# Decay selections on 128 rows, and a short convolution interleaved with a long one

### What does this kernel compute?

```python
u = a_half * jax.nn.sigmoid(b_half)
u = causal_depthwise_conv(u, conv_dw_w, conv_dw_b)          # 31 taps, 1024 channels
u = jax.nn.silu(layer_norm(u, conv_ln_w, conv_ln_b))
y_conv = u @ w_conv_out

xbc = jax.nn.silu(causal_depthwise_conv(xbc, ssm_conv_w, ssm_conv_b))   # 4 taps, 3072 channels
xs, bm, cm = jnp.split(xbc, [D_INNER, D_INNER + N_GROUPS * D_STATE], axis=-1)
...
def step(state, inp):
    xk, ak, bk, ck = inp
    acs = jnp.cumsum(ak, axis=1)
    seg = acs[:, :, None] - acs[:, None, :]
    decay = jnp.exp(jnp.where(causal, seg, -jnp.inf))
    cb = jnp.einsum("blgn,bsgn->blsg", ck, bk)
    y_diag = jnp.einsum("blsg,blsgj,bsgjp->blgjp", cb, decay, xk)
    y_off = jnp.einsum("blgn,bgjpn,blgj->blgjp", ck, state, jnp.exp(acs))
    ...
merged = jax.nn.sigmoid(g_conv) * y_conv + jax.nn.sigmoid(g_ssm) * y_ssm
```

### Which lines change?

The one-hot selections and the cumulated decays are 128 rows high instead of 64, with zeros in rows 64 to 127 (the identity's own zeros in `head_r`, a product with 0 in `acs_r`). On VectorE, each step of the short convolution (one tap of two channel tiles) is followed by one tap of the long convolution for two tiles. In the first group this goes on from tap 20. In the later ones the short convolution's first third moves ahead, between the second and the third head pair's results.

```diff
-                    mm(out[:, :], head_r[0:2 * NE, h:h + 1].broadcast_to([2 * NE, P]), acs_r[0:2 * NE, :], True, False)
+                    mm(out[:, :], head_r[:, h:h + 1].broadcast_to([P, P]), acs_r[:, :], True, False)
...
-                mm(out[:, :], two_heads_r[n % 2][0:2 * NE, :], acs_r[0:2 * NE, :]).then_inc(S("pair_acs_done"), 1)
+                mm(out[:, :], two_heads_r[n % 2][:, :], acs_r[:, :]).then_inc(S("pair_acs_done"), 1)
...
-                    pe.wait_ge(*at_count("later", 5))
+                    pe.wait_ge(*at_count("later", 6))
...
-                act.activation(two_heads_r[n % 2][0:2 * NE, :].rearrange("p (o a) -> p o a", o=2),
-                               head_r[0:2 * NE, 2 * n:2 * n + 2].bitcast(F32).rearrange("p (o a) -> p o a", a=1).broadcast_to([2 * NE, 2, 64]),
+                act.activation(two_heads_r[n % 2][:, :].rearrange("p (o a) -> p o a", o=2),
+                               head_r[:, 2 * n:2 * n + 2].bitcast(F32).rearrange("p (o a) -> p o a", a=1).broadcast_to([P, 2, 64]),
                                ACT.Copy).then_inc(S("two_heads"), 1)
...
-            def ssm_conv(g, two):
+            def ssm_conv(g, two, back):
+
                 if g >= 2 and two == 0:
                     dve.wait_ge(*at_count("group_sum_done", g - 1))
                 for tap in range(4):
...
                             dve.scalar_tensor_tensor(x, src, w, x, ALU.mult, ALU.add).then_inc(S("xbc_conv"), 1)
+                    taps(g, back + tap, min(back + tap + 1, TAPS))
...
-            dve.tensor_tensor(head_r[0:2 * NE, :], ident[0:2 * NE, 0:NE], ident[0:2 * NE, NE:2 * NE], ALU.add).then_inc(S("later"), 1)
+            dve.tensor_tensor(head_r[:, :], ident[:, 0:NE], ident[:, NE:2 * NE], ALU.add).then_inc(S("later"), 1)
+            dve.tensor_scalar(acs_r[2 * NE:P, :], constant("reset128", 0, T)[2 * NE:P, :], 0.0, None, ALU.mult).then_inc(S("later"), 1)
...
-            taps(0, 16, TAPS)
+            taps(0, 16, 20)
             for two in range(3):
-                ssm_conv(0, two)
+                ssm_conv(0, two, 20 + 4 * two)
...
-                taps(g + 1, 16, 20)
+                taps(g + 1, 16, 19)
                 weighted(g, 2)
                 diag_out(g, 1)
                 off_out(g, 2)
-                taps(g + 1, 20, 23)
+                ssm_conv(g + 1, 0, 19)
                 weighted(g, 3)
                 diag_out(g, 2)
                 off_out(g, 3)
                 if g:
                     group_out(g - 1)
-                taps(g + 1, 23, 26)
+                taps(g + 1, 23, 24)
                 diag_out(g, 3)
-                taps(g + 1, 26, TAPS)
-                for two in range(3):
-                    ssm_conv(g + 1, two)
+                ssm_conv(g + 1, 1, 24)
+                ssm_conv(g + 1, 2, 28)
```

More of the change, by code:

```diff
@@ L2369, in dve_mix2 @@
             dve.tensor_tensor(row_dtw[0:NE, :], row_tmp[0:NE, :], row_dt[0:NE, :], ALU.mult).then_inc(S("rows"), 1)
-            dve.wait_ge(*at_count("later", 4))
+            dve.wait_ge(*at_count("later", 5))
             dve.tensor_tensor(acs_r[NE:2 * NE, :], row_acs[0:NE, :], acs_r[0:NE, :].bitcast(F32), ALU.subtract).then_inc(S("later"), 1)
```

### What does the profiler show before the change?

How to read it: one execution, slowest core, us unless ns; L and a number is a source line. 1 busy time by engine, 2 the same in 40 slices (tenths; PEclk the granted TensorE clock), 3 DMA queues, 4 the chain that set the end, 5 groups by cost and what they waited for, 6 DMA issues and landing times. The chain is left out here.

```text
span 1964.0 us, 27613 instructions
## 1 busy us (share of the span) xinstructions
PE 1783.6 (91%) x10876; PEld 1287.4 (66%) x10876; DVE 990.5 (50%) x1366; ACT 553.5 (28%) x995; POOL 845.9 (43%) x408
## 2 busy tenths in 40 slices
PE   6999878998588875999989899999998999999997
PEld 4768658875233322688767677677776678888876
DVE  6586788452011112596868959566788232212101
ACT  3341462432222213423443424564000020010000
POOL 0421246340111110344242432424897667887874
PEclk8989999899799987999999999999999999999999
DMA  8821234415899997222122221213566223333331
GB/s 302 314 78 54 65 99 133 152 44 183 305 410 409 409 408 275 86 85 87 54 75 65 64 62 57 65 55 117 172 223 221 66 77 94 97 96 97 97 96 65
DMA packets 81758, 290.43 MB, mean 148 GB/s; under 512 B 11120, under 2 KB 11120, under 8 KB 81008
## 3 DMA queue, kind: packets, MB, share of 16 engines
q1 hardware_dynamic: 74880, 271.54, 39.9%
q10 hardware_dynamic: 2160, 8.91, 1.2%
q0 software_dynamic: 4608, 8.40, 1.1%
HBM read 282.25 MB, written 14.94 MB: 151 GB/s over the span
## 5 line engine op out<-in xcount | busy, mean ns | idle before, releaser
L2656 PE MATMUL bank<-arena 64*64 64x64 f32 (+4 forms) x1968 | 227.4, 375 | 53.1 <-ACT arena L1688 30.7
L2656 PE MATMUL bank<-h_lo,hi_ring 128*128 128x512 f32 x648 | 257.1, 397 | 0.0
L2599 POOL TENSOR_TENSOR lo_ring<-ring,hi_ring 128x1024 fp32r<-128x1024 f32 x52 | 145.4, 2799 | 247.3 <-ACT hi_ring L2593 247.3
L2656 PE MATMUL bank<-mix_h_hi,lo_ring 128*128 128x512 f32 x576 | 231.3, 401 | 0.0
L2656 PEld LDWEIGHTS bank<-arena 128*64 128x64 f32 (+2 forms) x1968 | 112.0, 154 | 152.7 <-issue 145.2
L2629 POOL TENSOR_TENSOR lo_ring<-ring,hi_ring 128x1024 fp32r<-128x1024 f32 x77 | 203.4, 2641 | 6.0
L2627 POOL TENSOR_TENSOR hi_ring<-ring,col 128x1024 fp32r<-128x1024 f32 x77 | 157.2, 2042 | 82.2 <-PE bank L2656 81.8
L2656 PE MATMUL bank<-mix_h_hi,hi_ring 128*128 128x512 f32 x416 | 168.1, 404 | 14.8 <-POOL lo_ring L2599 5.8
L2261 DVE SCALAR_TENSOR_TENSOR arena<-bank,col,arena 128x511 f32<-128x511 f32 (+14 forms) x240 | 156.6, 725 | 0.0
L2656 PEld LDWEIGHTS bank<-h_lo,hi_ring 128*128 128x128 f32 x648 | 123.3, 190 | 28.0
L2656 PE MATMUL bank<-ffn_h_hi,lo_ring 128*128 128x512 f32 x352 | 139.4, 396 | 0.0
(11 more groups left out here) (443 smaller groups left out, 3878.1 us busy)
## 6 DMA issues: line engine op xcount, KB each, us to landing
ring<-weights_dram SPq DMA_DIRECT2D x248, 512.0 KB, 3.6
arena<-weights_dram SPq DMA_DIRECT2D x150, 512.0 KB, 11.3
arena<-mod_weights_dram SPq DMA_DIRECT2D x54, 512.0 KB, 4.7
late<-mod_weights_dram SPq DMA_DIRECT2D x42, 512.0 KB, 3.6
arena<-y_dram ACTq DMA_DIRECT2D x8, 512.0 KB, 7.3
xT<-x_dram SPq DMA_DIRECT2D x2, 1024.0 KB, 7.6
xT<-x_dram SPq DMA_DIRECT2D x1, 2048.0 KB, 10.3
h_dram<-arena ACTq DMA_DIRECT2D x4, 512.0 KB, 8.3
```

Of the source, the lines that this page charges most:

```text
L2599: pool.tensor_tensor(ring_r[:, u % RING, :], ring[:, u % RING, :], hi_unit(u).bitcast(F32), ALU.subtract).then_inc(S("split"), 1)
L2656: return pe.matmul(out, lhsT, rhs, start=start, stop=stop, skip_group_check=True)
```

### What were the times without the change?

| what | value |
| --- | --- |
| median of 3 runs | 1967.15 us (1963.64 to 1971.7) |
| the profiled execution, its time | 1965.68 us |
| its span | 1964.0 us |
| TensorE busy | 1783.6 us, 91% |
| VectorE busy | 990.5 us, 50% |
| ScalarE busy | 553.5 us, 28% |
| GpSimd busy | 845.9 us, 43% |
| taps of the long convolution (L2261) | 240 instructions, 156.6 us |

### Did it help?

Change in run time: +1.8%.

The changed kernel took 2002.8 us (median of 4 runs, 1996.72 to 2006.81) against 1969.43 us for the kernel before, timed beside it. The ratio is 1.0185, with a 95% interval of 1.0155 to 1.0214: it is slower by about 33 us. The profiled execution of after took 2002.27 us, its span is 2000.6 us.

A forecast was written before the change was run, and what follows sets the result against it. The prediction took TensorE to bound the second mixer, waiting on VectorE at each group's end; 13.5 + 14 + 9 + 5 - 9 = +32.5 us of waits gave 1997 us, range 1976 to 2010.

The forecast's parts named there:

- main mechanism: At each group's end in the second mixer, the last taps come later, so the bank comes free some 13.5 us later.
- the sum: Second mixer's waits on TensorE: 13.5 + 14 + 9 + 5 - 9 = +32.5 us, perhaps a little less.
- Waits for VectorE: TensorE at three group banks and before the layer norm's mean: +13.5, +14, +9 and +5 us, 41.5 us more.
- Waits on lo_ring: TensorE's 8.9 us waits for split weights vanish, as earlier short-convolution results no longer hold ScalarE: -9 us.
- the first group's bank: Group 0: taps end near 901 instead of 875.6, while TensorE was done near 892: +9 us.
- the next: Bank of group 2, where TensorE arrived just as the taps ended: a new wait of about 14 us.
- the one after: Bank of group 3, where TensorE already waited 5.5 us for the taps: the wait becomes about 19, +13.5 us.
- before the mean: Before the mean of the layer norm, an estimated +5 us of waiting.
- the height is free: Selections on TensorE: 64 rows take 504 ns, the 128-row product 508, so taller ones cost only one small VectorE setup instruction.
- The other side: VectorE fills idle gaps, banks come free in time, lo_ring waits go, clock stays up: 1955 us; faster by over 0.5%: 0.06.

### Why was the prediction right, and where a term was wrong?

The main cause: interleaving moved the last taps of the long convolution to the end of VectorE's work for a group. Until the last tap, the two PSUM banks stay taken into which TensorE must project the next group first. TensorE's waits for the taps rose from 5.5 to 35.5 us. With the interleaving alone the kernel was 2.14% slower, with the taller selections alone 0.42% faster. With the taps run through before the short convolution's last two thirds (in the first group before all of it), all else kept, these waits fell to 2.6 us and the ratio to the kernel before to 0.9985.

- **The forecast of the time.** 1997 us with a range of 1976 to 2010 was forecast, 2002.8 us was measured. Direction and main mechanism were right: VectorE works in the order of its program, so the place of the last tap decides when the bank comes free, and TensorE stands behind that. That the time came so close is in part luck, because two effects that the sum put at nothing nearly cancelled.
- **The sum, as the profiles have it for the groups.** Waits for VectorE: 41.5 us more was forecast, 44.4 us more came. Waits on lo_ring, the lower part of the weights: -9 was forecast, -8.9 came. Put at nothing were the height, which made TensorE's work 10.4 us shorter and its waits for ScalarE's decays 4.1 us longer (they were 3.4 us before, 7.3 with the height alone and 3.6 with the order alone), and the clock, which made the same matmuls 6.0 us longer. 44.4 - 8.9 - 10.4 + 4.1 + 6.0 = +35.2 us, which is what the groups grew by.
- **The waits for VectorE, place by place.** For the taps it was 11.2 us at the first group's bank (forecast +9), 8.0 us at the next (+14), 13.7 us at the one after (5.5 before, so +8.2, where +13.5 was forecast) and 2.6 us before the mean (+5), together +30.0 us. The other 14.4 us stand a little earlier in the program: the short convolution's early third delays the fourth weighting, so that TensorE waits there 3.8 to 5.3 us each time. The prediction did not name this wait. TensorE then reaches the bank later by about as much and waits less there: 5.3 + 8.0 = 13.3 us where 14 was forecast, 5.3 + 8.2 = 13.5 where 13.5 was, and 3.8 + 2.6 = 6.4 where 5 was.
- **The waits on lo_ring: right number, wrong reason.** The forecast was that ScalarE gets the short convolution's first results sooner and so splits the next weights in time. In the traces it was GpSimd's subtraction that was held up: before, three of them took about 10 us each, where the median is 2.41 us, and the one looked at ended 2.2 us after VectorE's unbroken short convolution, though ScalarE's part was there when it began. With the taps in between, which read a bank, none in the groups took over 3.26 us. With the same order but taps that read SBUF one took 13.88 us, and 16.0 us of waits on lo_ring were back.
- **The step that failed: "the height is free".** It was read from two equal mean durations, 504 ns for a 64-row selection and 508 ns for the 128-row product beside it. Both were slow, because they stand beside each other: each of these weight loads followed 0.24 or 0.25 us of idle time. The comparison had to be with the plain projections' matmuls, which start 0.23 us apart, where these started 0.43 us apart. With the height alone TensorE's work in the groups fell from 386.96 to 376.57 us and the kernel took 1958.04 us against 1966.08 us, 8 us less.
- **The term that was missing: the clock.** After its long waits TensorE runs at the lower of its two clock levels for some us: after one of 11.22 us, at a granted clock of 0.50, the matmuls started 0.43 us apart instead of 0.23 us. With the order alone the groups grew by 39.5 us, 31.6 us of it waits, close to the 32.5 us forecast, and 7.8 us of it slower matmuls. In all, the kernel with the order alone took 2008.68 us, 42.6 us more than before, so the forecast had the loss about 10 us too low.
- **The other side.** A time of 1955 us was thought possible if VectorE finished each group so early that the banks were free in time. VectorE has no such reserve at the end of a group: in both orders it works there without a pause until the last step of the short convolution, but for two pauses of under 1 us in the first group before.

### What carries over to other kernels?

Before the work of an engine that runs in the order of its program is interleaved, ask for each of its inputs which read is the last one, and who waits for that buffer; the work that frees a buffer goes first, and work that only has to be done by the end of the round goes last. A mean duration tells little about a small matmul; look at the distance from start to start, and at whether the weight load overlaps the matmul ahead. When the engine that bounds the kernel waits longer, price also the matmuls at the lower clock behind each wait: here they added 7.8 us to 31.6 us of waits. A term that comes out at the forecast number can still have the wrong mechanism; follow the waiting instruction back to the one that was late. When a change has two parts, time each alone: here a gain of 0.4% was hidden under a loss of 2.1%.

### What did the runs show of the hardware?

- A matmul on 64 rows between matmuls on 128 rows costs both itself and its neighbour the overlap with their weight loads. The loads then stand 0.43 us apart with idle time ahead of each, instead of 0.23 us, at a granted clock of 1.00 in both stretches. With zeros in rows 64 to 127 the overlap is back. That the mixing of heights is the reason, and not another property of the 64-row operands, is inferred from the 128-row product that was slow beside them and became fast without a change of its own.
- The Trainium skill, page "TensorE: Matmul & The Clock Gate", section "Step-by-step: what each phase is for", says that the next weights load while the current matmul runs and that the number of rows doesn't matter for the load's time. The trace agrees on the time of a load (0.18 us for 64 rows, 0.19 us for 128) and on the overlap among 128-row matmuls, and differs where 64 and 128 rows alternate.
- VectorE and GpSimd held each other up when both worked on SBUF alone. A subtraction on GpSimd with a median of 2.41 us took up to 13.88 us while VectorE ran instructions without a pause that read SBUF alone, and at most 3.26 us in the changed kernel's groups, where every second step of VectorE read a PSUM bank. In the other direction, 15 of 180 taps that read SBUF took 1.1 to 2.9 us instead of 0.73 us, all of them while GpSimd subtracted; with the gated input in a bank the longest of the changed kernel's 240 taps took 0.74 us.
- After an idle time of 11.22 us TensorE's granted clock was 0.50 (1.2 GHz) from 907.5 to 911.3 us, and matmuls of 512 columns started 0.43 us apart; from 911.8 to 915 us it was 1.00 (2.4 GHz) and they started 0.23 us apart.
